# The first layer of an FFN from seven half-size block products per tile, tokens in two passes

**Trace summary.** The page is one execution under the profiler, slowest core; times in us unless marked ns, Lnnn a source line. Parts: engine busy times, 40 slices in busy tenths (PEclk is TensorE's granted clock), DMA queues, the critical chain, the costliest instruction groups (busy, mean ns, idle before and its releaser), DMA issues. The chain is left out here.

```text
span 2463.1 us, 39913 instructions
## 1 busy us (share of the span) xinstructions
PE 2299.4 (93%) x15431; PEld 2130.6 (86%) x15431; DVE 1154.1 (47%) x2060; ACT 802.2 (33%) x1795; POOL 285.3 (12%) x549
## 2 busy tenths in 40 slices
PE   6998798999877999857999999999999999999999
PEld 6977798999766899834899999878999999999997
DVE  4547766312758877634422233335333443333335
ACT  5355364444345666423312122213211111111110
POOL 1004221003203422244000000000000000000000
PEclk9999699999998999988999999999999999999999
DMA  5011442321110000176112132211111111111111
GB/s 155 27 35 44 144 129 86 109 103 35 45 37 1 1 2 18 48 235 211 42 49 52 39 86 52 86 48 52 52 52 52 35 52 52 35 52 52 35 35 69
DMA packets 177129, 156.73 MB, mean 64 GB/s; under 512 B 24770, under 2 KB 158069, under 8 KB 176884
## 3 DMA queue, kind: packets, MB, share of 16 engines
q1 hardware_dynamic: 158660, 120.37, 16.7%
q0 software_dynamic: 7136, 19.07, 2.6%
q10 hardware_dynamic: 11152, 14.80, 1.8%
HBM read 142.76 MB, written 15.59 MB: 64 GB/s over the span
## 5 line engine op out<-in xcount | busy, mean ns | idle before, releaser
L181 PE MATMUL ps<-brT_r,ff_wih 128*128 128x344 f32 x1008 | 322.4, 320 | 0.0
L183 PE MATMUL ps<-brT_r,ff_wi_r 128*128 128x344 f32 x1008 | 322.0, 319 | 0.0
L182 PE MATMUL ps<-xnT_r,ff_wih 128*128 128x344 f32 x1008 | 321.8, 319 | 0.0
L3935 ACT ACTIVATE ff_sa<-ps 128x344 f32<-128x344 f32 x66 | 30.2, 458 | 563.5 <-PE ps L183 563.5
L181 PEld LDWEIGHTS ps<-brT_r,ff_wih 128*128 128x128 f32 x1008 | 189.9, 188 | 1.0
L183 PEld LDWEIGHTS ps<-brT_r,ff_wi_r 128*128 128x128 f32 x1008 | 189.7, 188 | 0.0
L181 PE MATMUL ps<-x_r,mg_wh 128*128 128x344 f32 x576 | 185.2, 321 | 4.7 <-DVE xnT_r L169 4.7
L182 PEld LDWEIGHTS ps<-xnT_r,ff_wih 128*128 128x128 f32 x1008 | 189.1, 188 | 0.4
L182 PE MATMUL ps<-xnT_r,mg_wh 128*128 128x344 f32 x576 | 184.5, 320 | 0.0
L3971 DVE TENSOR_TENSOR x<-x,ps 128x512 f32<-128x512 f32 (+1 forms) x198 | 134.9, 686 | 100.9 <-PE ps L183 100.1
L183 PE MATMUL ps<-x_r,mg_w_r 128*128 128x344 f32 x552 | 176.4, 320 | 0.0
(11 more groups left out here) (667 smaller groups left out, 5625.7 us busy)
## 6 DMA issues: line engine op xcount, KB each, us to landing
ff_wi<-in_w_ffn_in SPq DMA_DIRECT2D x42, 512.0 KB, 5.1
mg_w<-in_w_in SPq DMA_DIRECT2D x23, 512.0 KB, 4.1
ff_wo<-in_w_ffn_out SPq DMA_DIRECT2D x11, 1024.0 KB, 4.9
s_pages<-in_cache_kv_slc SPq DMA_DIRECT2D x64, 128.0 KB, 4.7
s_pages<-in_cache_kv_slc POOLq DMA_DIRECT2D x64, 128.0 KB, 3.1
sc_X<-in_cache_kv_cmp SPq DMA_DIRECT2D x56, 128.0 KB
sc_X<-in_cache_kv_cmp POOLq DMA_DIRECT2D x56, 128.0 KB, 2.4
mg_w<-in_w_branch SPq DMA_DIRECT2D x23, 256.0 KB, 4.5
```

What stands on the lines that cost most here:

```text
L181: nc.tensor.matmul(out, wh, xh, start=(first and k == 0), stop=False)
L182: nc.tensor.matmul(out, wh, xl, start=False, stop=False)
L183: ins = nc.tensor.matmul(out, wl, xh, start=False, stop=(last and k == n - 1))
L3935: nc.scalar.activation(sa[:, s % 2, :], ps[:, s % 2, 0:BLK], ACT.Silu).then_inc(silued, 1)
```

**Timings so far.**

| what | value |
|---|---|
| median of 3 runs | 2464.04 us (2459.57 to 2468.47) |
| profiled execution: its time, its span | 2464.73 us, 2463.1 us |
| busy, TensorE matmuls / weight loads | 2299.4 us (93%) / 2130.6 us (86%) |
| busy, VectorE / ScalarE / GpSimd | 1154.1 us (47%) / 802.2 us (33%) / 285.3 us (12%) |
| granted clock of TensorE, mean | 0.967 |
| first recorded matmul of the FFN tiles after the first / last matmul of the second layer | 1719.7 us / 2458.1 us |

**Reference program.**

```python
def rmsnorm(x, g):
    xf = x.astype(F32)
    y = xf * lax.rsqrt(jnp.mean(xf * xf, axis=-1, keepdims=True) + EPS)
    return (y * g.astype(F32)).astype(x.dtype)

def merge_ffn(x, gate_raw, o_nsa, o_ml, o_mem, w_branch, w_out, norm_ffn, w_ffn_in, w_ffn_out):
    ...
    x = x + (g * yb).sum(2) @ w_out
    a, b = jnp.split(rmsnorm(x, norm_ffn) @ w_ffn_in, 2, axis=-1)
    return x + (jax.nn.silu(a) * b) @ w_ffn_out
```

**Modification.** A tile's gate and up weights, each cut into two halves along `D_MODEL`, form a 2 x 2 block matrix A (A11, A12 for the gate, A21, A22 for up; the buffer `S3` first holds A21). The tokens of a pass, cut into two halves of 256 (first pass) or 260 (second pass), form B. Instead of eight block products, seven are taken (Winograd's form of Strassen's scheme), of sums S1 to S4 of weights and T1 to T4 of activations that GpSimd makes; VectorE, ScalarE and GpSimd combine the seven results into gate and up (u2, u3, u4, c11, c12, c21, c22). One product is 4 steps of 3 matmuls, so a tile takes 84 matmuls of 256 or 260 columns in each of the two passes. All weights of both layers are read, summed and split once per pass. `jj` counts 44 tiles over both passes. The split first-layer weights go through rings of 14 raw (two tiles) and 9 high parts, the second layer's weights have one buffer, and `project` follows the tiles of even `jj`, for 8 pieces (first pass) or 10 (second). The stage before makes the first operands (its edits are left out here).

```diff
+class HalfProducts:
...
+    NP, NJ = 2, 2 * FJ
+    KINDS = ("A11", "S1", "S2", "S3", "S4", "A22", "A12")
+    PRODUCT = (1, 5, 6, 7, 3, 4, 2)
+    XKINDS = ("B11", "T1", "T2", "T3", "B22", "T4", "B21")
+    KH, HB, RING = KT // 2, 260, 9
...
+    def add_a(self, pool, jj, lo, hi):
+
+        for i in range(lo, hi):
+            out, a, b, op = (("S1", "S3", "A22", ALU.add), ("S2", "S1", "A11", ALU.subtract),
+                             ("S3", "A11", "S3", ALU.subtract), ("S4", "A12", "S2", ALU.subtract))[i]
+            if i in (1, 3):
+                pool.wait_ge(self.a_sum, 4 * jj + i)
+            if out != "S3" and jj >= 2:
+                pool.wait_ge(self.done[self.PRODUCT[self.KINDS.index(out)]], jj - 1)
+            self.nc.gpsimd.tensor_tensor(self.raw(jj, out), self.raw(jj, a), self.raw(jj, b), op).then_inc(self.a_sum, 1)
...
+    def high_a(self, act, jj, i):
+        n = 7 * jj + i
+        if i in (0, 4):
+            act.wait_ge(self.a_sum, 4 * jj + (3 if i == 0 else 4))
+        m = n - self.RING
+        if m >= 2:
+            act.wait_ge(self.done[self.PRODUCT[m % 7]], m // 7 + 1)
+        high(self.nc, self.hi(n), self.raw(jj, self.KINDS[i])).then_inc(self.a_high, 1)
+
+    def low_a(self, dve, jj, i):
+        n = 7 * jj + i
+        dve.wait_ge(self.a_high, n + 1)
+        if i == 2:
+            dve.wait_ge(self.a_sum, 4 * jj + 4)
+        low(self.nc, self.raw(jj, self.KINDS[i], True), self.raw(jj, self.KINDS[i]), self.hi(n)).then_inc(self.a_low, 1)
+
...
+    def product(self, pe, jj, i):
+        p, n = jj // FJ, 7 * jj + i
+        w = self.tokens(p, 0)[0]
+        pe.wait_ge(self.a_low, n + 1)
+        if jj % FJ == 0:
+            pe.wait_ge(self.x_low, 7 * p + i + 1)
+        wl, xl = self.raw(jj, self.KINDS[i], True), self.x_raw(p, self.XKINDS[i], True)
+        products(self.nc, self.bank(jj, self.PRODUCT[i]),
+                 [((self.hi(n)[:, k, :], wl[:, k, :]), (self.x_hi[i][:, k, 0:w], xl[:, k, :]))
+                  for k in range(self.KH)]).then_inc(self.done[self.PRODUCT[i]], 1)
...
+def stage_ffn(M, N, F):
...
+    items = lambda g: [(q, t) for q in range(2) for t in tiles(g)]
+    count = lambda g: 8 * min(g, GP) + 10 * max(g - GP, 0)
+    after = lambda jj: jj // 2 - 1 if jj % 2 == 0 and jj >= 2 else None
...
+                def load_a(jj, kind, s, half):
+                    j = jj % FJ
+                    sp.dma_start(F.raw(jj, kind), wiv[:, 4 * half:4 * half + 4, s, j * P:(j + 1) * P]
+                                 ).then_inc(in_a[jj % 2], 16)
+
+                def load_wo(g):
+                    j = 2 * (g % GP)
+                    sp.dma_start(wo[:, :, :], wov[:, j:j + 2, :]).then_inc(in_wo, 16)
+
+                for jj in range(1, NJ):
+                    if jj >= 3:
+                        sp.wait_ge(done[1], jj - 1)
+                    load_a(jj, "A11", 0, 0)
+                    if jj >= 3:
+                        sp.wait_ge(done[7], jj - 1)
+                    load_a(jj, "S3", 1, 0)
+                    if jj >= 3:
+                        sp.wait_ge(done[4], jj - 1)
+                    load_a(jj, "A22", 1, 1)
+                    if jj >= 3:
+                        sp.wait_ge(done[2], jj - 1)
...
+                        g = after(jj)
+                        sp.wait_ge(out_done, count(g))
+                        load_wo(g)
+                    if jj == FJ + 6:
...
+                for jj in range(NJ):
+                    w = width(jj)
+                    if jj + 1 < NJ:
+                        pool.wait_ge(in_a[(jj + 1) % 2], 64 * (jj // 2 + 1))
+                        F.add_a(pool, jj + 1, 0, 4)
...
+                    pool.wait_ge(u3_ok, jj + 1)
+                    pool.wait_ge(m5_kept, jj + 1)
+                    pool.wait_ge(u4_ok, jj + 1)
+                    nc.gpsimd.tensor_tensor(c22[:, 0:w], m5[:, 0:w], u3[:, 0:w], ALU.add).then_inc(c22_ok, 1)
...
+                    pool.wait_ge(c22_ok, jj + 1)
+                    pool.wait_ge(silued_r, jj + 1)
+                    nc.gpsimd.tensor_tensor(h[:, jj % 3, right(jj)], c12[:, 0:w], c22[:, 0:w], ALU.mult
+                                            ).then_inc(mult_r, 1)
...
-                def hidden(g):
...
+                    pe.wait_ge(wo_low, 2 * (g + 1))
...
+                for jj in range(NJ):
+                    for i in range(7):
+
+                        if i < 4 and jj:
+                            pe.wait_ge((u3_ok, c12_ok, c21_ok, c11_ok)[i], jj)
+                        if i >= 4:
+                            pe.wait_ge((m1_kept, m5_kept, u2_ok)[i - 4], jj + 1)
+                        F.product(pe, jj, i)
+                    if jj == 1:
+                        N.turn(pe, TT - 1)
+                    if after(jj) is not None:
+                        project(after(jj))
+                project(NG - 1)
...
+                for jj in range(NJ):
...
+                    act.wait_ge(done[1], jj + 1)
+                    if jj >= 2:
+                        act.wait_ge(mult_l, jj - 1)
+                    nc.scalar.activation(m1(jj)[:, 0:w], F.bank(jj, 1), ACT.Copy).then_inc(m1_kept, 1)
...
+                    elif more:
+                        F.high_a(act, jj + 1, 0)
...
+                    act.wait_ge(done[5], jj + 1)
+                    if jj >= 1:
+                        act.wait_ge(mult_r, jj)
+                    nc.scalar.activation(m5[:, 0:w], F.bank(jj, 5), ACT.Copy).then_inc(m5_kept, 1)
+                    if jj >= 1:
+                        high_h(jj - 1)
...
+                    elif more:
+                        F.high_a(act, jj + 1, 1)
+                        F.high_a(act, jj + 1, 2)
...
+                    if jj and jj % 2 == 0:
+                        split_wo(jj // 2 - 1, 1)
...
+                    act.wait_ge(c12_ok, jj + 1)
+                    nc.scalar.activation(c12[:, 0:w], c12[:, 0:w], ACT.Silu).then_inc(silued_r, 1)
...
+                    act.wait_ge(c11_ok, jj + 1)
+                    nc.scalar.activation(c11(jj)[:, 0:w], c11(jj)[:, 0:w], ACT.Silu).then_inc(silued_l, 1)
...
+                    if jj % 2:
+                        split_wo(jj // 2, 0)
...
+                def add(g, jj):
...
                         nc.vector.tensor_tensor(dst, dst, ps[0:m, 4 + i % 4, :], ALU.add).then_inc(added, 1)
...
+                        if n % 2 and n < 8 and jj + 1 < NJ:
+                            F.low_a(dve, jj + 1, 3 + n // 2)
...
+                for jj in range(NJ):
...
+                    if more:
+                        F.low_a(dve, jj + 1, 0)
+                    dve.wait_ge(done[6], jj + 1)
...
+                    nc.vector.tensor_tensor(u2[:, 0:w], F.bank(jj, 6), m1(jj)[:, 0:w], ALU.add).then_inc(u2_ok, 1)
...
+                    nc.vector.tensor_tensor(u4[:, 0:w], m5[:, 0:w], u2[:, 0:w], ALU.add).then_inc(u4_ok, 1)
+                    if jj >= 1:
+                        low_h(jj - 1)
+                    if jj and jj % 2 == 0:
+                        split_wo(jj // 2 - 1, 0)
+                    if more:
+                        F.low_a(dve, jj + 1, 1)
...
```

More of the change, by code:

```diff
@@ L190, in build @@
     with top:
-        cst = top.enter_context(nc.sbuf_tensor("cst", [P, NCONST], F32))
+        cst, cstR = pair(nc, top, "cst", [P, NCONST])
         x2, x2R = pair(nc, top, "x2", [P, TT, D])
@@ L3679, in _ @@
                     sp.dma_start(w1[:, 4 * i:4 * i + 4, :], wv[:, 4 * i:4 * i + 4, 512:1024]).then_inc(in_w[i], 16)
-                for s in range(2):
-                    sp.dma_start(f_raw[:, :, s, :], fv[:, :, s, 0:P]).then_inc(in_f, 16)
+                for n, s, half in (("S3", 1, 0), ("A22", 1, 1), ("A11", 0, 0), ("A12", 0, 1)):
+                    sp.dma_start(F.raw(0, n), fv[:, 4 * half:4 * half + 4, s, 0:P]).then_inc(F.in_f, 16)
                 sp.dma_start(N.gain[:, :], I["norm_ffn"].rearrange("(k p) -> p k", p=P),
@@ L3790, in _ @@
                         N.store(dve, u - 1)
[L3791 to L3800, removed]
+                    if u in (7, 8):
+                        F.low_x(dve, 0, u - 7)
+def stage_ffn(M, N, F):
+    nc, I, O, xnT, ps, x2, cst = (M[k] for k in ("nc", "I", "O", "xnT", "ps", "x2", "cst"))
@@ L3801, in stage_ffn @@
     wiv = I["w_ffn_in"].rearrange("(k p) (s n) -> p k s n", p=P, s=2)
     wov = I["w_ffn_out"].rearrange("(j p) n -> p j n", p=P)
-    NG, NT = FJ // 2, 2 * TT
-    with Stage(nc, "ff") as st:
[L3805 to L3822, removed]
+    NJ, NG, GP = F.NJ, FJ, FJ // 2
@@ new lines, in stage_ffn @@
+    tiles = lambda g: range(0, 4) if g < GP else range(4, TT)
+    items = lambda g: [(q, t) for q in range(2) for t in tiles(g)]
+    count = lambda g: 8 * min(g, GP) + 10 * max(g - GP, 0)
+    after = lambda jj: jj // 2 - 1 if jj % 2 == 0 and jj >= 2 else None
+    with Stage(nc, "ff") as st:
+        F.ring = st.pair("a", [P, 14, F.KH, P])
+        F.hi_ring = st.sb("ah", [P, F.RING, F.KH, P], FR)
+        h, hl = st.pair("h", [P, 3, 2 * F.HB])
```

(233 more changed lines are left out.)

198 lines of the change are left out of this document (110 added, 88 removed).

**Predicted.** The prediction took TensorE to bound the FFN, each matmul costing its pitch. It summed 2464 - 59 (saved matmuls) + 110 (pair stalls) + 25 (start, change of passes, end) = 2540 us, 8 times in 10 between 2490 and 2585.

**Outcome.** The edit cost 5.5% of the run time.

The changed kernel takes 2601.5 us (median of 4 runs, 2600.16 to 2602.18) against 2462.2 us of the kernel before on the same chip: 1.055 times as long, 95% interval 1.0536 to 1.0571. The profiled execution took 2601.2 us, its span is 2598.6 us. The work up to the FFN ends at the same place (1693 us; before 1694 us), so all of the loss lies in the FFN.

A forecast was written before the change was run, and what follows sets the result against it.

The forecast's parts named there:

- Saved matmul time: FFN first layer: 3168 matmuls of 344 columns (491 us) become 3696 of 256 or 260 (432 us), 59 us less.
- The stall in each pair of tiles: Even tiles: TensorE waits on work behind the odd tile's late weight block, 5 us in each of 22 pairs, 110 us.
- end of VectorE's chain near 15 us: Even tile: VectorE's in-order splits, u2, u4 and u3 end near 15 us, and the projection waits for the last.
- ScalarE held the copy of product 5: Even tile: ScalarE's split (0.6 us) precedes this copy, so TensorE's sixth product, due at 7 us, waits until about 9 us.
- Start, change of passes and end: Filling the first two tiles, the change of passes and the last weight load add about 25 us.
- the project phase and the odd tile should run at TensorE's rate: FFN projections and odd tiles: they run at TensorE's rate, with no time added to the sum.
- The strongest way to the other side: Loads under 3 us, sums in half the time: 1 us stall per pair, 2447 us; chance of faster 0.08.

**Why the prediction was right on the way and too low on the time.**

The prediction was 2540 us, between 2490 and 2585; measured were 2601.5 us. Its direction and its mechanism held; it left out one term of the sum.

- **Saved matmul time.** Forecast 59 us, from 0.155 us per matmul of 344 columns and 0.117 us for 256 or 260. The FFN's busy time, corrected for the lower clock, fell by 765 - 714 = 51 us. Most of the other 8 us lies in the reckoning: ahead of a wait the last matmul is counted with its whole 0.28 us, where the next start would have followed after 0.12 us. With 52 gaps in the FFN that is about 8 us of busy time that the pitch does not have (an estimate). With both queues reordered and the sums of the weights left out, where TensorE has 11 gaps, the same reckoning gives 58 us.
- **The stall in each pair of tiles.** Forecast 5 us in each of 22 pairs, 110 us: the odd tile's last weight block can be loaded only when the even tile starts, its sums and split follow, and the copy of product 5, the weight splits and so the projection stand behind it in in-order queues. Measured: 131.5 us of idle TensorE in all, 95 us of it in these pairs (71 + 4 us before projections, 20 us before the sixth product). With this order undone in both queues, and all work kept, the kernel took 2502.8 us: 99 us of the 139 us of loss, the lower clock behind the waits included. VectorE's part of it alone gave 2512.5 us, ScalarE's alone 2603.8 us. So the main cause of the outcome is shown: VectorE split blocks of the odd tile, the first of them late, ahead of second-layer weights that the projection needed sooner, and this held 89 us. How much of it is the late block's no run separates: in one pair's trace its split cost VectorE 1.1 us, and two further splits of the odd tile with u3, which stood ahead of the second weight split, 1.5 us. The prediction did not name these two splits. Its end of VectorE's chain near 15 us after the even tile's start was met (14.8 us) in part by luck, since the pieces that it names add up to about 13.5 us (an estimate from durations in the traces). That ScalarE held the copy of product 5 as well, which the prediction named in the same breath, cost nothing by itself, since the projection waited for VectorE in any case.
- **Start, change of passes and end.** Forecast 25 us; measured 131.5 - 95 = 36 us, among them 9.5 us in the second tile, 9.5 us at the change of passes and 5.6 us before the last projection.
- **The term that failed: "the project phase and the odd tile should run at TensorE's rate".** They did not. After each idle stretch of about 3.7 us the granted clock fell from 2.4 to 1.2 GHz for the start of the projection (0.42 us from matmul to matmul instead of 0.23). Over the FFN 114 us of work ran at the lower level and cost 57 us, as large as all that the seven products saved; 43 of the 57 us lie in the pairs of tiles, the rest at the start, the change of passes and the end. With the idle time before the projections filled by matmuls of no use the fall went away in nearly all pairs and the kernel took 2569.7 us, 32 us less with more work. The sum of the prediction with its own terms as measured, and this one: 2462 - 51 + 95 + 36 + 57 = 2599 us.
- **The strongest way to the other side** (loads under 3 us, sums in half the time, so that the chain hides: 2447 us) was sound in its sizes in part: the median load landed in 3.0 us. The sums took 1.3 us each, as forecast. With the sums left out and the buffers filled with a constant at 0.53 us each, the same order still lost: 2521.3 us.

What the prediction did not have at all is that GpSimd's sums slow VectorE. With the queues reordered, work of VectorE with two inputs in SBUF took 1.32 us instead of 0.42 us and 1.78 us instead of 0.68 us beside the sums; with the sums replaced by writes of a constant both durations returned and the kernel took 2455.8 us, against 2502.8 us. The Trainium skill, "SBUF — State Buffer", section "Who interferes with whom", states that a VectorE instruction with two SBUF inputs contends with a GpSimd instruction that reads SBUF, and not with one that only writes it; these two runs agree: the same piece of VectorE's work took 1.32 us beside the sums and 0.42 us beside the writes. Writing the constant also shortens GpSimd's own time, so the 47 us between the two runs are not contention alone. In the pair read, VectorE's chain from this piece to the last second-layer weight split ran without a break, took 6.39 us with the sums and 3.30 us without them, and waited for no sum, while the projection waited 1.3 us for its end. So the waits before the projections, 24 us in all, come of the lengthening; how the other 23 us are shared out was not measured.

Even with the order mended the seven products do not pay here: they save 51 to 58 us, and 2502.8 us stay above the 2462 us of before; without the sums at all the kernel is only 0.4% faster.

**What to carry to other kernels.**

When a scheme trades matmuls for sums on other engines, follow one late operand through each in-order queue and ask what stands behind it that does not need it: here the order of VectorE's splits was worth 89 us. Any forecast of a new stall on TensorE should carry a second term for the clock after it, read from the granted clock beside earlier gaps; here it was 57 us on 131 us of idle time. Sums given to GpSimd are not free for VectorE: price them with VectorE's two-input work beside them.

**What the runs showed of the hardware.**

- Idle gaps of about 1 us before the sixth product left the granted clock at the upper level; those of about 3.7 us before the projection were followed by a fall in nearly every pair (mean of the stretch from 1983.2 to 1987.6 us: 0.61). The kernel with both queues reordered, with gaps of 1.3 us before the projections, kept the upper level in nearly all pairs.
- A `memset` of 128x512 on GpSimd (0.53 us) left VectorE's two-input work at its own duration (0.42 us for 128x256, 0.69 us for a split of 128x512, both beside the writes); a sum of the same size (1.34 us) lengthened it by up to 1.1 us in the pair shown.
